# The three products of each 128-row slice of the weights stand together instead of product by product

## What was changed

`terms` takes the loop over the slice `j` outside and the three products inside, in an order in which the two that share a stationary operand are neighbours: high x high and high activation x low weight for `tok` and `wide`, and, through a second list `by_weights`, high x high and low activation x high weight for `chan`. The waits for the low parts move to the second matmul. The helper `mm` is replaced by direct calls everywhere, with the same arguments.

```diff
--- before.py
+++ after.py
@@ -1796,16 +1796,17 @@
 
     read = [[] for _ in range(8)]
 
-    def mm(o, l, r, start, stop):
-        return pe.matmul(o, l, r, start=start, stop=stop, skip_group_check=True)
-
     def claim(*banks):
         for b in banks:
             for sem, value in read[b]:
                 W.wait_ge(sem, value)
 
     def terms(xh, xl, h, l, n):
-        return [(xa, wt, j) for xa, wt in ((xh, h), (xl, h), (xh, l)) for j in range(n)]
+
+        return [(xa, wt, j) for j in range(n) for xa, wt in ((xh, h), (xh, l), (xl, h))]
+
+    def by_weights(xh, xl, h, l, n):
+        return [(xa, wt, j) for j in range(n) for xa, wt in ((xh, h), (xl, h), (xh, l))]
 
     def high(m, tt, ci):
         n = NORM_BANKS[tt][ci]
@@ -1829,11 +1830,10 @@
             if si == 0:
                 claim(*banks)
         for i, (xa, wt, j) in list(enumerate(terms(K.XH, K.XL, h, l, 4)))[6 * half:6 * half + 6]:
-            if i == 4:
+            if i == 1:
                 W.wait_ge(S["xl"], x)
-            if i == 8:
                 W.wait_ge(S["lo"], 2 * n + 2)
-            e = mm(o, xa[:, 4 * si + j, t], wt[:, j, :], i == 0 and si == 0, i == 11 and si == 1)
+            e = pe.matmul(o, xa[:, 4 * si + j, t], wt[:, j, :], start=i == 0 and si == 0, stop=i == 11 and si == 1, skip_group_check=True)
         e.then_inc(S["slot"], 1)
 
     def chan(u, si, nt):
@@ -1846,12 +1846,11 @@
         W.wait_ge(S["xh"], x)
         if si == 0:
             claim(*banks)
-        for i, (xa, wt, j) in enumerate(terms(K.XH, K.XL, h, l, 4)):
-            if i == 4:
+        for i, (xa, wt, j) in enumerate(by_weights(K.XH, K.XL, h, l, 4)):
+            if i == 1:
                 W.wait_ge(S["xl"], x)
-            if i == 8:
                 W.wait_ge(S["lo"], 2 * n + 2)
-            e = mm(o, wt[:, j, cols], xa[:, 4 * si + j, :], i == 0 and si == 0 and nt % 2 == 0, i == 11 and si == 1)
+            e = pe.matmul(o, wt[:, j, cols], xa[:, 4 * si + j, :], start=i == 0 and si == 0 and nt % 2 == 0, stop=i == 11 and si == 1, skip_group_check=True)
         e.then_inc(S["slot"], 1)
 
     def wide(n, tt, hf, kbase, chunk, first, last, emptied):
@@ -1862,11 +1861,10 @@
         if first:
             claim(q)
         for i, (xa, wt, j) in enumerate(terms(K.HH, K.HL, h, l, 2)):
-            if i == 2:
+            if i == 1:
                 W.wait_ge(S["hl"], chunk + 1)
-            if i == 4:
                 W.wait_ge(S["lo"], 2 * n + 2)
-            e = mm(K.bank[q], xa[:, kbase + j, t], wt[:, j, cols], first and i == 0, last and i == 5)
+            e = pe.matmul(K.bank[q], xa[:, kbase + j, t], wt[:, j, cols], start=first and i == 0, stop=last and i == 5, skip_group_check=True)
         e.then_inc(S["slot"], 1)
         if last and emptied == "x":
             read[q] = [(S["xnew"], 4 * sched.ends.index(n) + q + 1)]
...
@@ -2026,7 +2024,7 @@
 
         for h in range(4):
             q = slice(h * P, h * P + P)
-            t = mm(o[:, q], left[:, q], right[:, q], True, True)
+            t = pe.matmul(o[:, q], left[:, q], right[:, q], start=True, stop=True, skip_group_check=True)
         return t
 
     def turn4(o, src):
...
```

More of the change, by code:

```diff
@@ L1900, in scores @@
             for q, key, n in part:
-                t = mm(K.ps[:, o:o + n], q, key, True, True)
+                t = pe.matmul(K.ps[:, o:o + n], q, key, start=True, stop=True, skip_group_check=True)
                 o += n
@@ L1927, in pv @@
                 c = sp[i] + j * P
-                t = mm(K.bank[b][:, 64 * i:64 * i + 64], a.PTb[k % 2][:, c:c + P], values[i][j], j == 0, j == nb - 1)
+                t = pe.matmul(K.bank[b][:, 64 * i:64 * i + 64], a.PTb[k % 2][:, c:c + P], values[i][j], start=j == 0, stop=j == nb - 1, skip_group_check=True)
         t.then_inc(S["pt"], 1)
@@ L1958, in bias_lines @@
             for h in range(4):
-                t = mm(K.bank[b][:, h * P:h * P + P], c.relb[:, 4 * hh + h, :], c.onehot, True, True)
+                t = pe.matmul(K.bank[b][:, h * P:h * P + P], c.relb[:, 4 * hh + h, :], c.onehot, start=True, stop=True, skip_group_check=True)
             t.then_inc(S["pt"], 1)
@@ L1983, in sc6 @@
             g = c.gg[:, 4 * tt:4 * tt + 4]
-            mm(o[:, 4 * tt:4 * tt + 4], c.tab["cum"], g, True, True)
-            mm(o[:, 8 + 4 * tt:12 + 4 * tt], c.tab["blk"], g, True, True)
+            pe.matmul(o[:, 4 * tt:4 * tt + 4], c.tab["cum"], g, start=True, stop=True, skip_group_check=True)
+            pe.matmul(o[:, 8 + 4 * tt:12 + 4 * tt], c.tab["blk"], g, start=True, stop=True, skip_group_check=True)
             for i in range(2):
-                t = mm(o[:, 16 + 8 * tt + 4 * i:20 + 8 * tt + 4 * i], c.tab["sel"][:, P * i:P * i + P], g, True, True)
+                t = pe.matmul(o[:, 16 + 8 * tt + 4 * i:20 + 8 * tt + 4 * i], c.tab["sel"][:, P * i:P * i + P], g, start=True, stop=True, skip_group_check=True)
         t.then_inc(S["pt"], 1)
@@ L2056, in dn_kq @@
         for h in range(4):
-            t = mm(o[:, h * P:h * P + P], c.ARG[:, tt, h * P:h * P + P], c.tab["cum"], True, True)
+            t = pe.matmul(o[:, h * P:h * P + P], c.ARG[:, tt, h * P:h * P + P], c.tab["cum"], start=True, stop=True, skip_group_check=True)
         t.then_inc(S["rot"], 1)
@@ L2066, in dn_aq @@
                 kq = c.KQ[:, tt, 2 * hp + h, :]
-                t = mm(o[:, h * SEQ:h * SEQ + SEQ], kq[:, 0:P], kq, True, True)
+                t = pe.matmul(o[:, h * SEQ:h * SEQ + SEQ], kq[:, 0:P], kq, start=True, stop=True, skip_group_check=True)
             t.then_inc(S["rot"], 1)
@@ L2130, in scan_u @@
             q = slice(h * P, h * P + P)
-            t = mm(o[row, q], c.Er[:, tt, h * P + ro:h * P + ro + 64], c.ST[:, q], True, True)
+            t = pe.matmul(o[row, q], c.Er[:, tt, h * P + ro:h * P + ro + 64], c.ST[:, q], start=True, stop=True, skip_group_check=True)
         t.then_inc(S["rot"], 1)
@@ L2151, in scan @@
             if n:
-                mm(o[row, q], c.QE[:, h, tt * P + ro:tt * P + ro + 64], c.ST[:, q], True, False)
-            t = mm(o[row, q], c.QKTv[row, tt, cols], u[:, q], n == 0, True)
+                pe.matmul(o[row, q], c.QE[:, h, tt * P + ro:tt * P + ro + 64], c.ST[:, q], start=True, stop=False, skip_group_check=True)
+            t = pe.matmul(o[row, q], c.QKTv[row, tt, cols], u[:, q], start=n == 0, stop=True, skip_group_check=True)
         t.then_inc(S["rot"], 1)
```

## What the kernel has to compute

```python
def conv_ffn(h, w_up, conv_w, conv_b, w_down):
    ...
    u = h @ w_up
    ...
    return (jax.nn.silu(gate) * val) @ w_down
...
    qkv = (h @ w_qkv).reshape(B, S, 3, N_DIL, N_HEADS, HEAD_DIM)
...
    x = x + (jax.nn.silu(h2 @ w_gate[l]) * (h2 @ w_up[l])) @ w_down[l]
```

## Baseline

| | before |
|---|---|
| time, median of 3 runs | 1364.69 us |
| the profiled execution's own time | 1364.15 us |
| its span in the trace | 1362.3 us |
| PE busy | 1299.7 us (95%), 7834 matmuls |
| PEld (weight loads) busy | 1131.0 us (83%), 7834 loads |
| DVE / ACT busy | 838.4 us (62%) / 668.0 us (49%) |
| granted TensorE clock, mean | 0.972 |
| `chan`: matmuls of each of the three products | 1152, load mean 194 ns |
| `tok`: matmuls of each of the three products | 496, load mean 193 ns |
| `wide`: matmuls of each of the three products | 392, load mean 191 ns |

### Profiler output for the unedited kernel

One profiled execution on the slowest core, in us unless ns is written; L12 is line 12 of the kernel. 1 busy time (PEld: TensorE's weight loads), 2 busy tenths in 40 slices (PEclk: granted clock), 3 DMA queues, 4 the chain that ended last, 5 costly groups with the idle time before them and its releaser, 6 DMA issues.

```text
span 1362.3 us, 19433 instructions
## 1 busy us (share of the span) xinstructions
PE 1299.7 (95%) x7834; PEld 1131.0 (83%) x7834; DVE 838.4 (62%) x1432; ACT 668.0 (49%) x1086; POOL 172.2 (13%) x228
## 2 busy tenths in 40 slices
PE   5999999999899999999989999989988999999998
PEld 4878788777699999767769999978877977899997
DVE  5476646755466666756456766675788457644443
ACT  5444534454355555545555555555863333544442
POOL 0062204421000000032100000011025100000000
PEclk9999999999699999889999999998999999899999
DMA  7542325322045555443323555446142224355551
GB/s 279 186 157 91 124 93 185 124 93 94 31 156 209 188 186 187 146 145 101 116 93 127 216 185 186 172 145 253 63 145 85 81 80 171 135 201 186 186 186 62
DMA packets 27977, 199.20 MB, mean 146 GB/s; under 512 B 3104, under 2 KB 3120, under 8 KB 4592
## 3 DMA queue, kind: packets, MB, share of 16 engines
q1 hardware_dynamic: 26928, 192.98, 39.4%
q0 software_dynamic: 816, 4.68, 1.0%
q10 hardware_dynamic: 144, 0.30, 0.1%
HBM read 195.33 MB, written 2.62 MB: 145 GB/s over the span
## 4 chain that ended last, share of the span: by engine, by line
PE 86%; DVE 6%; ACT 4%; POOL 2%; issue 1%; DMA 1%; POOLq 0%; DVEq 0%; ACTq 0%
PE ps L1800 82%; PE ps L1914 2%; DVE wl L1360 1%; ACT wh L1113 1%; POOL small L971 1%; PE ps L1889 1%; PE ps L1816 1%; DVE arena L1618 1%; POOL arena L997 1%; ACT arena L1157 1%; ACT arena L1121 1%; PE ps L1939 0%; DVE x L1368 0%; DVE arena L1380 0%; DMA arena<-in_c 0%
## 5 line engine op out<-in xcount | busy, mean ns | idle before, releaser
L1113 ACT ACTIVATE wh<-raw 128x1024 fp32r<-128x1024 f32 (+1 forms) x366 | 374.6, 1050 | 327.5 <-PE ps L1800 326.6
L1360 DVE TENSOR_TENSOR wl<-raw,wh 128x1024 fp32r<-128x1024 f32 (+1 forms) x366 | 438.5, 1224 | 106.0 <-ACT wh L1113 105.9
L1800 PE MATMUL ps<-arena 128*128 128x64 f32 (+7 forms) x1128 | 177.4, 301 | 15.5 <-ACT arena L1157 3.9
L1800 PE MATMUL ps<-XH,wh 128*128 128x256 f32 x1152 | 189.1, 287 | 0.0
L971 POOL TENSOR_TENSOR small<-small,keep 128x16 f32<-128x16 f32 (+2 forms) x36 | 72.3, 2007 | 921.8 <-DVE small L1373 532.1
L1800 PE MATMUL ps<-XL,wh 128*128 128x256 f32 x1152 | 187.0, 285 | 0.0
L1800 PE MATMUL ps<-XH,wl 128*128 128x256 f32 x1152 | 185.9, 284 | 0.0
L1800 PEld LDWEIGHTS ps<-arena 128*128 128x128 f32 (+4 forms) x1128 | 149.0, 192 | 43.8 <-issue 15.8
L1800 PEld LDWEIGHTS ps<-XH,wh 128*128 128x128 f32 x1152 | 162.7, 194 | 5.3 <-issue 3.3
L1800 PEld LDWEIGHTS ps<-XL,wh 128*128 128x128 f32 x1152 | 161.1, 194 | 0.0
L1800 PEld LDWEIGHTS ps<-XH,wl 128*128 128x128 f32 x1152 | 159.9, 193 | 0.0
(11 more groups left out here) (182 smaller groups left out, 1167.7 us busy)
## 6 DMA issues: line engine op xcount, KB each, us to landing
raw<-in_w SPq DMA_DIRECT2D x181, 1024.0 KB, 4.9
scr<-arena POOLq DMA_DIRECT2D x1, 1536.0 KB, 11.3
raw<-in_w SPq DMA_DIRECT2D x2, 528.0 KB, 3.6
x<-in_x SPq DMA_DIRECT2D x2, 512.0 KB, 4.9
arena<-scr POOLq DMA_DIRECT2D x1, 1024.0 KB, 8.0
out<-x SPq DMA_DIRECT2D x2, 512.0 KB, 2.6
arena<-in_c POOLq DMA_DIRECT2D x1, 908.0 KB, 5.1
arena<-in_a POOLq DMA_DIRECT2D x1, 800.0 KB, 5.0
```

The lines of the kernel that those rows point to most:

```text
L1113: s.activation(K.wh[n % RING][:, o], K.raw[n % RAW][:, o], ACT.Copy).then_inc(S["hi"], 1)
L1360: v.tensor_tensor(K.wl[n % RING][:, o], K.raw[n % RAW][:, o], K.wh[n % RING][:, o].bitcast(F32), ALU.subtract).then_inc(S["lo"], 1)
L1800: return pe.matmul(o, l, r, start=start, stop=stop, skip_group_check=True)
```

## Timing with the edit

New time over old: 1.004, so close to no change.

| | before | after |
|---|---|---|
| time, median of 20 runs each | 1360.98 us (1355.88 to 1368.07) | 1367.14 us (1361.21 to 1371.27) |
| ratio to before | | 1.004, 95% interval 1.0025 to 1.0055 |
| span of the profiled execution | 1362.3 us | 1366.2 us |
| granted TensorE clock, mean | 0.972 | 0.973 |

The kernel is slower by 0.4%: 5.4 us of 1361 by the ratio, while the two medians lie 6.2 us apart.

What follows compares the result with a forecast made beforehand. The prediction took TensorE to bound the kernel, busy 1299.7 of 1362.3 us. It summed 1364.7 + 2 us for earlier waits - 0 for reordering to about 1366 us, with a range of 1346 to 1373.

Steps and rivals of the forecast that it cites:

- TensorE bounds the kernel: Wherever the change acts, TensorE was taken as the bound: busy for 1299.7 of 1362.3 us.
- reordering saves nothing: In the reordered products, every matmul keeps its own weight load, 7834 to 7834, so reordering alone saves 0.
- At most 13 ns are the load's: Matmul spacing is about 107 ns per 256 columns plus 13 ns; weight loads account for at most those 13 ns.
- The rival of the forecast: Repeated stationary slices' loads omitted or free: 2040 pairs at 13 ns, 27 us, hence 1338 us; faster by over 1%: 0.15.
- Earlier waits cost 2 us: Low halves wl, XL and HL are asked for one to seven matmuls earlier, estimated at 2 us more in all.
- the halves are mostly long ready: Matmuls waited once for wl, 1.0 us, and once for HL, 0.7 us, so low halves were taken as mostly ready.

## Afterwards

### Why the prediction was right, and the term it mis-sized

**The cause of the outcome.** The change makes the kernel 0.4% slower (1.0025 to 1.0055) because in the feed-forward products, where the weights are stationary, the matmul that reads the low half of the activations (XL) moves from fifth to second place, so that TensorE waits for VectorE at the start of each of the three feed-forward stages: the weight load of that matmul waits for XL three times in the change, 1.3 us in all, and not at all before. Moving this wait alone, with the old order, gave a ratio of 1.0025 (1.0004 to 1.0045); moving the waits for the low halves of the weights or of the output products' inputs gave 1.0003 each. The change with only the first such call of each weight slot left in the old order took 1360.04 us, a ratio of 1.0002 (0.9981 to 1.0022): no loss is left that the interval can tell. The same wait early with the old order and the other two waits early as well took 1368.87 us, 1.0047 (1.003 to 1.0063), so the order has no visible part in it.

**TensorE bounds the kernel, and reordering saves nothing: right.** The forecast said that every matmul has a load of its own, and that neighbours with the same stationary slice would not spare it. After the change there are 7834 loads for 7834 matmuls, and the spacings are 120 ns for 256 moving columns and 227 ns for 512, as before. With one and the same slice in all twelve matmuls of a call it was still 120 ns and 7834 loads. In the dense stretch from 1182 to 1360 us of the trace before, each of 1231 matmuls starts 3.84 us earlier than the one of the same rank after the change: there the new order neither gains nor loses.

**At most 13 ns are the load's: right as a bound, half of it seen.** The forecast split the 120 ns between the starts of two matmuls of 256 moving columns into 107 ns for the columns and 13 ns beside them, and held that at most these 13 belong to the weight load. With 64 stationary columns instead of 128 the spacing fell to 114 ns, about half of the 13 gone. The Trainium skill, TensorE: Matmul & The Clock Gate, section "LDWEIGHTS (loading the stationary operand)", says that a load's time goes with the columns of the stationary operand; the trace agrees that fewer columns load faster, 0.13 us recorded for 64 columns and 0.19 us for 128, though not in proportion. The rival of the forecast, 2040 repeated loads left out at 13 ns for a gain of 27 us, had a price that this bears out as an upper bound and a condition that does not hold.

**Earlier waits cost 2 us: the right sign, mis-sized.** The forecast's sum was 1364.7 + 2 us. The measured difference is 5.4 us, and the forecast time of 1366 lies so near the measured 1367.14 by luck: the 1364.69 us that it started from was itself high, and with 20 runs the kernel before takes 1360.98 us. The term that was too small is the 2 us, and the step behind it is "the halves are mostly long ready". It was read from the two waits of matmuls in the trace before, 1.0 us for the weights' low half and 0.7 us for the output inputs'; XL did not appear among them, because four matmuls stood in front of its first use, 0.99 us at each of the three feed-forward stages, and covered it. The wait that costs had no row of its own, but the waits before held a sign that XL is not long ready behind a normalisation: at 17 and 907 us, in two others, transposes waited for the instruction that makes it (released by, us in total, times, longest us):

```profile
PE ps L1816 <- DVE XL L1388: 2.9, 2, 2.5
```

**The idle time is only a part of the 5.4 us.** The new wait is 0.35 us where the matmul rows show it, and with added transposes elsewhere all three stages showed it there, 1.0 us in all; the rows of the weight loads have 1.3 us for it in the change itself. The rest is not seen as waiting. What the traces show beside it is TensorE's granted clock. Two executions of the same instructions took 1362.3 and 1353.0 us, with mean clocks of 0.972 and 0.983; in one of them the clock was 0.51 from 604 to 614 us, behind idle times of 1.65 and 0.69 us, and 1.00 in the other behind the same ones. That place goes with the time: of eleven profiled executions (without added transposes, and with whole slices) the six that took more than 1363 us have a mean clock of 0.74 from 600 to 620 us and the five that took less have 1.00, whether XL is waited for early or not. Two of the eleven, the change and then XL alone early:

```profile
600.00:620.00 20.00, 17.40 (x60) 11.54 (x58) 11.34 (x26) 7.82 (x17) 8.24 (x11) 0.74 0.26 96
600.00:620.00 20.00, 17.67 (x93) 13.16 (x92) 13.76 (x36) 12.33 (x28) 9.52 (x15) 1.00 0.31 107
```

And the early XL wait makes the slower kind of execution the common one: of 55 executions of the change, of all waits early, of XL alone early and of the change with each wait as late as its order allows, 48 took more than 1363 us, and 44 had a mean clock of 0.975 or less; of 60 of the five kernels in which the feed-forward products wait for XL late, the change included with its first call in the old order, 15 and 19 did. The mean clock is not the whole of it either: among executions at 0.970 to 0.973, 14 of the change have a median of 1368.2 us and 16 of the kernel before one of 1365.1 us.

**What stays open.** That the XL wait shifts or lengthens TensorE's low-clock stretches, and so costs four to five times its own length, is argued from these counts and profiles and not shown. A trial of it settled nothing: 98 added transposes raised the mean clock of the kernel before from 0.978 to 0.983, but left its time at a ratio of 0.9994 (0.9973 to 1.0015) and the change so filled at 1.0052 (1.0029 to 1.0074). 28 of them ran where TensorE was not idle, at 1.5 us per 14, and the idle time of 1.65 us at that place near 600 us was left as it was; the filled change kept a lower clock than the filled kernel before, 0.979 to 0.983. Matmuls put right in front of the XL wait were not tried.

No variant beat the kernel before: the best of the reordered ones equals it.

### What to carry to other kernels

A matmul order that puts equal stationary slices side by side is worth nothing where every matmul still issues its own load; count the loads in the trace first. Before a use of some operand is moved forward, look at what stands between its producer and that use now: an operand whose wait has no row may be covered by just the matmuls that the new order takes away. If the new order is wanted for other reasons, keep the old one in the first call behind a producer; here that won back the whole loss, as far as the interval of 0.2% tells.

### What the runs showed of the hardware that was not expected

The weight load of a 128x128 fp32r slice is, by the run with half slices, not hidden completely even in a dense run: with 64 stationary columns for 128 the spacing falls from 120 to 114 ns, and at most 13 of the 120 ns are the load's. At the lower clock nothing beside the columns shows: in the trace of the change, at a granted clock of 0.50, ten spacings of 256-column matmuls take the 2.13 us from 1174.57 to 1176.70, 213 ns each, which is twice the 107 ns.

With identical instructions and identical idle times of 1.65 and 0.69 us, TensorE's granted clock fell to 0.51 for the next 10 us in one execution and stayed at 1.00 in another, and the spans differ by 9.3 us. So a single profile of a kernel this long cannot carry a difference of half a per cent; 12 to 20 timed runs of each could.

A higher mean clock that is bought with added matmuls need not give a shorter time: 98 added transposes raised the mean from 0.978 (26 executions) to 0.983 (12 executions), and the time stayed at a ratio of 0.9994 (0.9973 to 1.0015). What the added work cost, 3 us for the 28 that ran where TensorE was not idle, is part of that.
